# Adding the forgetting heads' mask on GpSimd instead of VectorE in an eight-core decoder-layer kernel

## The chip, the cores and the metric

The kernel runs on the eight cores of one Trainium2 chip. Each core computes 64 of the 512 tokens of a layer from start to end; the cores exchange nothing while they run. The time of an execution is device time in microseconds (us) of the slowest core. A span is the time from the first to the last instruction of one core in the profile.

## What is computed

One decoder layer in float32, cut to what matters here:

```python
h = rms_norm(x, attn_norm_g)
q_n, k/v for 3 branches, gates, q_f, k_f, v_f, f_l, m_a, m_b = split(h @ w_in)
y_nsa  = nsa_attention(...)          # 8 heads, 3 branches each: compressed, selected, window
log_f  = log_sigmoid(f_l + f_bias)   # forgetting heads: 8 heads
logits = q_f @ k_f.T * scale + (cum[t] - cum[s])
p      = masked_softmax(logits, s <= t)
y_fox  = p @ v_f
x = x + (sigmoid(m_a) * (y_nsa @ P_A) + sigmoid(m_b) * (y_fox @ P_B)) @ w_out
u, v = split(rms_norm(x) @ w_up)
x = x + (gelu(causal_dwconv3(u)) * v) @ w_down
out = rms_norm(x, final_norm_g)
```

With 512 tokens, d_model 2048 and d_ff 5632 nearly all bytes are weights: each core reads some 265 MB of them.

## The kernel before

**Tiling.** A core keeps 66 tokens of its own (64 and a halo of two) on the partitions for attention logits. Weights stream in halves of 128 x 1024. Each half is split into a high part (`w_hi`, ScalarE) and a low part (`w_lo`, VectorE: L1205 in the first stage, L1382 in the late stage), and TensorE multiplies with three products (L559 to L561) or two (L565, L566).

**Attention steps.** Attention is a list of 32 steps: 24 for the NSA heads, then 8 for the forgetting heads (`FOX`), one a head. The work of every engine is written out by hand, with semaphores between the engines. TensorE, for step a: one piece of the projection of the core's own columns, the scores of step a (L754 for a forgetting head), another piece, the transposes of the probabilities of step a - 1 (L764), further pieces, the value product of step a - 2 (L784). ScalarE copies the transposes (L1042) and the value product (L1048), takes the exponentials (L1052), makes `w_hi`, and copies finished projection results out of PSUM (L970). VectorE, for step a: normalizes the probabilities of step a - 1 (L1346, L1348 for a forgetting head, L1350 for the others), makes `w_lo` halves, adds the bias row to the scores and takes the maximum (L1367, L1375).

**Bias rows.** A step adds a 66 x 512 row (`row(i)`, in the tiles `bias` and `bias_h`) to its scores. There are 16 rows: 0 to 7 for the NSA heads, 8 to 15 for the forgetting heads, in five places (`ROWS`). GpSimd's queue loads them in a loop (L1533 to L1539): row i waits until row i - 5 has been read for the last time (`logit_ok`), then its DMA is issued. Rows 8 to 15 hold the decay of one head for all tokens, without the causal mask. The mask (`mask`, 66 x 512, loaded early by L1523) is added by VectorE: `fox_bias(h)` (L1323 to L1328) is called at the end of the logits of the step before (L1376, L1377), waits for the row to land, adds the mask in place and counts `foxb_ok`. The logits of a forgetting head wait for `foxb_ok` (L1365).

**After the loop** GpSimd's queue loads two more tensors (L1541, L1543), which the end of the attention output and the last norm need.

**What follows attention.** The late stage streams the weights of the branch products, `w_out`, `w_up` and `w_down` through up to 17 places in SBUF, in loads of 1 MB by SyncE. Some of these loads wait for attention: load 7 for the scores of forgetting head 3 (L531), load 8 for the value product of forgetting head 3 (L533), loads 12 and 15 for the last logits and the last value product (L540, L542).

Of the kernel before, what the change touches and what calls it, by code (L numbers as in the profile page):

```python
# [20 lines left out]
HEADS, GROUPS, BRANCHES = 8, 2, 3  # L21
HPG = HEADS // GROUPS
OWN, HALO = SEQ // CORES, 2
Q = OWN + HALO
# [110 lines left out]
STEPS = [(2 * p_ + i_, b_) for p_ in range(HEADS // 2) for b_ in (CMP, SLC, WIN) for i_ in range(2)] + [(h_, FOX) for h_ in range(HEADS)]  # L135
N_STEPS, N_NSA = len(STEPS), 3 * HEADS
# [62 lines left out]
ROWS, ROWS_FIXED = 5, 3  # L199


def row_loaded(i):
    return 16 * (i // ROWS + 1)


def row_free(i):
    return 6 * (i // 2) + 5 + i % 2 if i < HEADS else N_NSA + i - HEADS + 1
# [54 lines left out]
def build(nc, t_in):  # L262
    F32, F32R = mybir.dt.float32, mybir.dt.float32r
    ACT, ALU, AX = mybir.ActivationFunctionType, mybir.AluOpType, mybir.AxisListType
# [8 lines left out]
    def place(name, shape, dt=F32):  # L273
        size = 4 * int(np.prod(shape[1:]))
        off = used[0]
        used[0] += -(-size // 32) * 32
        assert BASE + used[0] <= 229376, (name, used[0])
        return at(name, off, shape, dt)
# [24 lines left out]
    mask = place("mask", [P, SEQ])  # L303
# [89 lines left out]
    def sem(name):  # L393
        return ctx.enter_context(nc.semaphore(name))


    xo_in, cols_in, fl_in, ident_in, tab_in, mask_in, w2_in, r_out = (
        sem(n) for n in ("xo_in", "cols_in", "fl_in", "ident_in", "tab_in", "mask_in", "w2_in", "r_out"))
    row_in = [sem(f"row_in{i}") for i in range(ROWS)]
    after_ps, after_ok, after_out, foxb_ok = sem("after_ps"), sem("after_ok"), sem("after_out"), sem("foxb_ok")  # L400
# [38 lines left out]
    def row(i):  # L439
        slot = i % ROWS  # L440
        return bias[0:Q, slot, :] if slot < ROWS_FIXED else bias_h[0:Q, slot - ROWS_FIXED, :]
# [722 lines left out]
    def _(dve):  # L1164
        V = nc.vector
# [154 lines left out]
        V.tensor_copy(kc[:], pb[0][:, 0:GROUPS * N_CMP])  # L1320
        V.tensor_copy(vc[0:N_CMP].rearrange("p g d -> p (g d)"), pb[1][0:N_CMP, 0:GROUPS * P]).then_inc(cmp_ok, 1)
        dve.wait_ge(gates_ok, 1)
        def fox_bias(h):  # L1323
            if h == 0:
                dve.wait_ge(mask_in, 48)
            i = HEADS + h
            dve.wait_ge(row_in[i % ROWS], row_loaded(i))
            V.tensor_tensor(row(i), row(i), mask[0:Q, :], ALU.add).then_inc(foxb_ok, 1)  # L1328

        def finish(a):  # L1330
            if a >= 3 and y_last(a - 3):

                c = a - 3
                dve.wait_ge(yh_ok, y_sum(c) + 1)
                high, low = (y[:, y_heads(c), :].rearrange("p h q -> p (h q)") for y in (y_hi, y_lo))
                V.tensor_tensor(low, pb[PV_BANK][:, 0:Q if STEPS[c][1] == FOX else 2 * Q], high.bitcast(F32), ALU.subtract).then_inc(y_ok, 1)
            if 1 <= a <= N_STEPS:

                h, b = STEPS[a - 1]
                s, r = st[0:Q, 2 + (a - 1) % 2:3 + (a - 1) % 2], st[0:Q, 4:5]  # L1340
                w = N_CMP if b == CMP else SEQ
                p = p_sb[0:Q, (a - 1) % 2, 0:w]
                dve.wait_ge(exp_done, a)
                if b == CMP:
                    link(V.tensor_scalar(s, s, 1.0e-30, None, ALU.max))
                link(V.reciprocal(r, s))  # L1346
                if b == FOX:
                    V.tensor_scalar(p, p, r, None, ALU.mult).then_inc(p_ok, 1)  # L1348
                else:
                    V.tensor_scalar(p, p, r, gates[0:Q, 3 * h + b:3 * h + b + 1], ALU.mult, ALU.mult).then_inc(p_ok, 1)  # L1350

        def logits(a):
            if a < N_STEPS:

                h, b = STEPS[a]
                m = st[0:Q, 5:6]
                dve.wait_ge(score_done, a + 1)
                if a >= 2:
                    dve.wait_ge(pt_done, a - 1)
                w = N_CMP if b == CMP else SEQ  # L1360
                if b == CMP:
                    dve.wait_ge(row_in[h % ROWS], row_loaded(h))
                added = row(h if b != FOX else HEADS + h)
                if b == FOX:
                    dve.wait_ge(foxb_ok, h + 1)  # L1365
                shift = added[:, CMP_BLOCK - 1::CMP_STRIDE] if b == CMP else added
                ins = V.tensor_tensor_reduce(out=p_sb[0:Q, a % 2, 0:w], in0=pb[SCORE_BANKS[a % 2]][0:Q, 0:w], in1=shift, scale=1.0,  # L1367
                                             scalar=-3.0e38, op0=ALU.add, op1=ALU.max, accum_out=m)
                ins.then_inc(logit_ok, 1)
                dve.wait_ge(logit_ok, a + 1)  # L1370
                if b == CMP:

                    V.tensor_scalar(st[0:Q, a % 2:a % 2 + 1], m, -1.0e20, -1.0, ALU.max, ALU.mult).then_inc(max_ok, 1)
                else:
                    V.tensor_scalar(st[0:Q, a % 2:a % 2 + 1], m, -1.0, None, ALU.mult).then_inc(max_ok, 1)  # L1375
                if N_NSA <= a + 1 < N_STEPS:  # L1376
                    fox_bias(STEPS[a + 1][0])  # L1377

        def late_low(n):
            dve.wait_ge(late_hi, n + 1)  # L1380
# [90 lines left out]
        for a in range(N_STEPS):  # L1471
            to, late_to = splits_to(a, 0), late_made(a, 0)
            mid = (n + to + 1) // 2
            finish(a)
            run(n, mid)
            logits(a)
            run(mid, to)
            late_run(m, late_to)
            n, m = to, late_to
# [27 lines left out]
    @block.gpsimd  # L1507
    def _(pool):
        pool.dma_start(onehot[:], t_in["onehot"]).then_inc(tab_in, 16)
        pool.wait_ge(tab_ok, 1)  # L1510
        pool.dma_start(tabx[0:REL_BUCKETS, :], t_in["rel_bias_table"]).then_inc(tab_in, 16)
        pool.wait_ge(x_in[3], 16)
        pool.dma_start(w_small[:], t_in["w_small"].rearrange("p (k n) -> p k n", k=KT)).then_inc(fl_in, 16)
        pool.dma_start(fb[:], t_in["fox_forget_bias"].to_broadcast([P, HEADS])).then_inc(fl_in, 16)
        pool.dma_start(tri[:], t_in["tri"]).then_inc(fl_in, 16)

        pool.wait_ge(r_ok, 1)
        pool.dma_start(r_dram.ap(), r_sb[:]).then_inc(r_out, 16)
        pool.dma_start(w2[:, 0, :], t_in["cmp_w2_k"][0]).then_inc(w2_in, 16)
        pool.dma_start(w2[:, 1, :], t_in["cmp_w2_v"][0]).then_inc(w2_in, 16)  # L1520
        for i in range(3):
            r0, r1 = 22 * i, 22 * i + 22
            pool.dma_start(mask[r0:r1, :], t_in["mask"][r0:r1, :]).then_inc(mask_in, 16)  # L1523
        pool.wait_ge(r_out, 16)

        def bias_row(h):
            return bass.AP(r_dram, h * R_LEN, [[1, Q], [1, SEQ]])

        pool.wait_ge(after_ok, 1)
        pool.dma_start(after_dram.ap(), after[:]).then_inc(after_out, 16)  # L1530
        pool.wait_ge(after_out, 16)
        pool.wait_ge(q_kept, 4)
        for i in range(2 * HEADS):  # L1533
            if i == ROWS_FIXED:
                pool.wait_ge(kv_used, ORD[LAST_HALF["key", N_KEY - 1]] + 1)
            if i >= ROWS:
                pool.wait_ge(logit_ok, row_free(i - ROWS))
            source = bias_row(i) if i < HEADS else bass.AP(after_dram, (i - HEADS) * SEQ, [[0, Q], [1, SEQ]])
            pool.dma_start(row(i), source).then_inc(row_in[i % ROWS], 16)  # L1539
        pool.wait_ge(merged_ok, 4)  # L1540
        pool.dma_start(xo_tok[0:Q, :], t_in["x_tok"]).then_inc(xt_in, 16)  # L1541
        pool.wait_ge(late_used, LATE_END["brb", 7] + 1)
        pool.dma_start(gfin[0:OWN, :], t_in["final_norm_g"].rearrange("(a n) -> a n", a=1).to_broadcast([OWN, D_MODEL])).then_inc(gf_in, 16)  # L1543
# [110 lines left out]
```

## Time and profile before

| | us |
|---|---|
| runs of the kernel | 1078.41 and 1139.47, median 1108.94 |
| the profiled execution | 1078.41 |
| its span (core 0, the slowest) | 1076.6 |
| TensorE busy | 986.5 (92%) |
| VectorE busy | 726.2 (67%) |
| ScalarE busy | 601.9 (56%) |
| GpSimd busy | 16.2 (2%) |

The time outside the span is 1.8 us. Busy time is a mean over stages with different limits. The NSA steps begin near 340 us, the steps of the forgetting heads run from about 533 to 572 us, the late stage follows. In the rows below a start is in us from the start of the span. In the chain of waits, which is followed back from the last instruction, each piece is what the end of the kernel waited for at that moment. "issue" is time in which an engine waited for nothing that the profile shows. In a timeline the bracket tells the idle time ahead of an instruction and which engine ended it.

### The profile page before, as it was taken

To read this page: it belongs to the slowest core of one execution; us is meant where nothing else is said; L and a number is where in the kernel's file an instruction comes from. 1 tells how busy PE (TensorE), PEld (TensorE's weight loads), DVE (VectorE), ACT (ScalarE), POOL (GpSimd) and SP (SyncE) were. 2 spreads that over 40 slices of the span, in tenths; PEclk is the share of its full clock that TensorE was granted. 3 is DMA by queue.
4 is the path that set the end of the run, shared out by engine and by line. 5 is a ranking of instruction groups with operands and counts; after the bars stand their busy time and mean duration, and the time that the engine had idled before them with its cause. 6 is when DMAs were issued, how large, how long until landed. Compare 5 with 4: busy or idle time off the path is not lost.

```text
span 1076.6 us, 11650 instructions; the slowest of 8 cores (1062.9 to 1076.6 us)
## 1 busy us (share of the span) xinstructions
PE 986.5 (92%) x4290; PEld 690.6 (64%) x4290; DVE 726.2 (67%) x988; ACT 601.9 (56%) x762; POOL 16.2 (2%) x34
## 2 busy tenths in 40 slices
PE   8889999999999999979998998899889998889874
PEld 5667787777777777645555565566566675556552
DVE  5861334243433444468887998798989999888887
ACT  6612423333332332356667877777776787667664
POOL 0010000000000000000000000000000000000000
PEclk9989999999999999989998999788887999899988
DMA  9632877466574444696889999999999999999991
GB/s 272 173 98 61 222 202 215 141 182 152 153 176 147 140 122 117 199 323 202 241 246 323 337 315 334 344 342 335 342 338 336 345 346 322 343 347 329 342 343 36
DMA packets 51399, 266.01 MB, mean 247 GB/s; under 512 B 6359, under 2 KB 6615, under 8 KB 31246
## 3 DMA queue, kind: packets, MB, share of 16 engines
q1 hardware_dynamic: 49696, 261.34, 76.8%
q0 software_dynamic: 1648, 3.94, 1.7%
q8 instruction: 34, 0.56, 0.2%
q14 instruction: 21, 0.17, 0.1%
HBM read 264.70 MB, written 0.56 MB: 246 GB/s over the span
## 4 chain that ended last, share of the span: by engine, by line
PE 59%; DMA 17%; DVE 15%; ACT 4%; issue 3%; SPq 1%; ACTq 0%; DVEq 0%
PE bank L559 13%; PE bank L561 13%; PE bank L560 13%; DMA ring<-in_w_up_v 9%; DVE w_lo L1382 8%; PE bank L635 4%; PE bank L637 4%; PE bank L636 4%; DMA ring<-in_w_own 4%; DMA ring_piece<-in_w_up_v 3%; ACT w_hi L1065 2%; DMA x<-in_x_all 2%; DVE conv L1420 1%; DVE w_lo L1205 1%; PE bank L598 1%
## 5 line engine op out<-in xcount | busy, mean ns | idle before, releaser
L1382 DVE TENSOR_TENSOR w_lo<-ring,w_hi 128x1024 fp32r<-128x1024 f32 x317 | 371.1, 1220 | 54.1 <-ACT w_hi L1065 52.9
L1065 ACT ACTIVATE w_hi<-ring 128x1024 fp32r<-128x1024 f32 x317 | 318.9, 1050 | 55.5 <-PE bank L561 28.4
L1205 DVE TENSOR_TENSOR w_lo<-ring,w_hi 128x1024 fp32r<-128x1024 f32 x152 | 183.6, 1221 | 191.6 <-ACT w_hi L957 190.6
L957 ACT ACTIVATE w_hi<-ring 128x1024 fp32r<-128x1024 f32 x152 | 157.0, 1054 | 204.7 <-PE bank L561 100.9
L559 PE MATMUL bank<-w_hi,ho 128*66 128x512 f32 x432 | 181.3, 420 | 8.5 <-DVE w_lo L1382 7.4
L561 PE MATMUL bank<-w_hi,ho 128*66 128x512 f32 x432 | 174.0, 403 | 0.0
L560 PE MATMUL bank<-w_lo,ho 128*66 128x512 f32 x432 | 173.9, 403 | 0.0
L559 PE MATMUL bank<-h_hi,w_hi 128*128 128x512 f32 x256 | 105.0, 410 | 10.1 <-DVE w_lo L1205 3.5
L565 PE MATMUL bank<-w_hi,a_st 128*128 128x512 f32 x176 | 84.6, 481 | 24.3 <-DVE w_lo L1382 23.3
L561 PE MATMUL bank<-h_hi,w_lo 128*128 128x512 f32 x256 | 102.5, 400 | 0.0
L560 PE MATMUL bank<-h_lo,w_hi 128*128 128x512 f32 x256 | 102.4, 400 | 0.0
L559 PEld LDWEIGHTS bank<-w_hi,ho 128*66 128x66 f32 x432 | 61.7, 143 | 54.0 <-DVE w_lo L1382 16.1
L561 PEld LDWEIGHTS bank<-w_hi,ho 128*66 128x66 f32 x432 | 61.6, 143 | 41.6 <-issue 1.2
L565 PE MATMUL bank<-w_hi,ho 128*128 128x512 f32 x176 | 77.2, 439 | 9.7 <-DVE w_lo L1382 9.6
L560 PEld LDWEIGHTS bank<-w_lo,ho 128*66 128x66 f32 x432 | 61.8, 143 | 37.3 <-issue 3.7
L566 PE MATMUL bank<-w_lo,a_st 128*128 128x512 f32 x176 | 79.7, 453 | 0.0
L635 PE MATMUL bank<-w_hi,h_hi 128*128 128x512 f32 x192 | 76.0, 396 | 1.8 <-DVE w_lo L1205 1.8
L637 PE MATMUL bank<-w_hi,h_lo 128*128 128x512 f32 x192 | 75.7, 394 | 0.0
L636 PE MATMUL bank<-w_lo,h_hi 128*128 128x512 f32 x192 | 75.6, 394 | 0.0
L566 PE MATMUL bank<-w_lo,ho 128*128 128x512 f32 x176 | 74.1, 421 | 0.0
L565 PEld LDWEIGHTS bank<-w_hi,a_st 128*128 128x128 f32 x176 | 39.9, 227 | 45.2 <-DVE w_lo L1382 37.9
L559 PEld LDWEIGHTS bank<-h_hi,w_hi 128*128 128x128 f32 x256 | 49.0, 191 | 25.9 <-issue 4.8
(227 smaller groups left out, 1009.4 us busy)
## 6 DMA issues: line engine op xcount, KB each, us to landing
ring<-in_w_own SPq DMA_DIRECT2D x96, 512.0 KB, 6.2
ring<-in_w_up_u SPq DMA_DIRECT2D x41, 1024.0 KB, 26.8
ring<-in_w_up_v SPq DMA_DIRECT2D x40, 1024.0 KB, 28.7
ring<-in_w_down SPq DMA_DIRECT2D x38, 1024.0 KB, 28.9
ring<-in_w_key SPq DMA_DIRECT2D x32, 512.0 KB, 5.9
ring<-in_w_out SPq DMA_DIRECT2D x15, 1024.0 KB, 23.1
ring<-in_w_val SPq DMA_DIRECT2D x24, 512.0 KB, 6.1
ring<-in_w_bra SPq DMA_DIRECT2D x8, 1024.0 KB, 12.0
```

Source lines behind the costliest of these rows:

```text
L559: mm(dst, l_hi, r_hi, start=first, stop=False)
L560: mm(dst, l_hi, r_lo, start=False, stop=False)
L561: return mm(dst, l_lo, r_hi, start=False, stop=final)
L565: mm(dst[:], both_parts, r_hi, start=first, stop=False)
L566: return mm(dst[:], both_parts, r_lo, start=False, stop=final)
L635: mm(bank[:], h_hi[:, kk, tk], w_hi[b][:, w], start=kk == 0, stop=False)
L636: mm(bank[:], h_hi[:, kk, tk], w_lo[b][:, w], start=False, stop=False)
L637: last = mm(bank[:], h_lo[:, kk, tk], w_hi[b][:, w], start=False, stop=kk == KT - 1)
L957: A(w_hi[b][:], ring1[slot][:], ACT.Copy).then_inc(kv_hi, 1)
L1065: A(w_hi[b][:], ring2_half(n), ACT.Copy).then_inc(late_hi, 1)
L1205: V.tensor_tensor(w_lo[b][:], ring1[ring1_slot(n)[0]][:], w_hi[b][:].bitcast(F32), ALU.subtract).then_inc(kv_lo, 1)
L1382: V.tensor_tensor(w_lo[b][:], ring2_half(n), w_hi[b][:].bitcast(F32), ALU.subtract).then_inc(late_lo, 1)
```

## The change

`fox_bias` moves from VectorE's program to GpSimd's. It is called in the loop that loads the rows, one row behind the loads: once the DMA of row i is issued, GpSimd waits for row i - 1 to land, adds the mask to it and counts `foxb_ok`. The last row's mask is added after the loop. The waits of the logits for `foxb_ok` stay.

```diff
-        def fox_bias(h):
-            if h == 0:
-                dve.wait_ge(mask_in, 48)
-            i = HEADS + h
-            dve.wait_ge(row_in[i % ROWS], row_loaded(i))
-            V.tensor_tensor(row(i), row(i), mask[0:Q, :], ALU.add).then_inc(foxb_ok, 1)
-
...
-                if N_NSA <= a + 1 < N_STEPS:
-                    fox_bias(STEPS[a + 1][0])
...
+        def fox_bias(i):
+
+            if i == HEADS:
+                pool.wait_ge(mask_in, 48)
+            pool.wait_ge(row_in[i % ROWS], row_loaded(i))
+            nc.gpsimd.tensor_tensor(row(i), row(i), mask[0:Q, :], ALU.add).then_inc(foxb_ok, 1)
+
...
             pool.dma_start(row(i), source).then_inc(row_in[i % ROWS], 16)
+            if i > HEADS:
+                fox_bias(i - 1)
+        fox_bias(2 * HEADS - 1)
         pool.wait_ge(merged_ok, 4)
```

## Rows read from the trace of the kernel before

**Rows 1.** Spans and granted TensorE clock of the cores: the slowest and the quickest.
```profile
core 0: 1076.6 us, clock 0.935
...
core 4: 1062.9 us, clock 0.944
```

**Rows 2.** Line L1328, the mask's additions on VectorE (ns min/median/max, first and last start).
```profile
L1328 DVE TENSOR_TENSOR bias_h<-bias_h,mask x4: 676/678/686, 533.1 to 558.0; 66x512 f32<-66x512 f32 x4
L1328 DVE TENSOR_TENSOR bias<-bias,mask x4: 676/676/679, 540.9 to 562.7; 66x512 f32<-66x512 f32 x4
```

**Rows 3.** Busy time by stretch of the forgetting heads' steps (GpSimd is POOL).
```profile
core 0: us, PE busy (x) PEld busy (x) DVE busy (x) ACT busy (x) POOL busy (x), PEclk, DMA share, GB/s
533.00:545.00 12.00, 9.82 (x51) 5.48 (x49) 9.63 (x21) 7.54 (x15) 1.58 (x3) 1.00 1.02 303
545.00:565.00 20.00, 20.00 (x112) 12.93 (x112) 18.60 (x43) 12.51 (x26) 0.53 (x1) 1.00 0.74 228
```

**Rows 4.** The chain of waits, 536 to 545 us.
```profile
536.69 0.60 DVE bias_h L1328
537.28 1.14 DVE w_lo L1205
...
538.53 0.49 DVE p_sb L1348
...
539.07 0.46 PE bank L764 x4
...
541.63 0.24 PE bank L561
...
541.90 0.02 ACT gate_m L970
...
543.02 0.71 ACT p_sb L1052 x2
```

**Rows 5.** Timeline of TensorE: transposes of forgetting heads 0, 1, 3 and 7.
```profile
539.07 0.46 PE L764 MATMUL bank<-ident,p_sb 66*128 66x66 f32 x4 [0.41 <-DVE p_sb L1348]
...
544.49 0.47 PE L764 MATMUL bank<-ident,p_sb 66*128 66x66 f32 x4 [1.77 <-DVE p_sb L1348]
...
552.72 0.41 PE L764 MATMUL bank<-ident,p_sb 66*128 66x66 f32 x4
...
570.88 0.70 PE L764 MATMUL bank<-ident,p_sb 66*128 66x66 f32 x4 [3.94 <-DVE p_sb L1348]
```

**Rows 6.** Timeline of VectorE in the same stretch.
```profile
534.02 0.16 DVE L1346 RECIPROCAL st<-st 66x1 f32<-66x1 f32 x1 [0.27 <-ACT p_sb L1052]
...
551.83 0.48 DVE L1348 TENSOR_SCALAR p_sb<-p_sb,st 66x512 f32<-66x512 f32 x1
...
557.22 0.68 DVE L1367 CUSTOM_DVE_ANT_0 p_sb<-bank,bias_h 66x512 f32<-66x512 f32 x1
...
564.46 0.69 DVE L1367 CUSTOM_DVE_ANT_0 p_sb<-bank,bias 66x512 f32<-66x512 f32 x1 [0.16 <-PE bank L754]
...
568.88 1.22 DVE L1382 TENSOR_TENSOR w_lo<-ring,w_hi 128x1024 fp32r<-128x1024 f32 x1 [2.41 <-ACT w_hi L1065]
```

**Rows 7.** Timeline of GpSimd: loads of rows 9, 11, 12, 13, 14 and 15.
```profile
508.36 0.53 POOL L1539 DMA_DIRECT2D bias_h<-after_dram x1 [17.29 <-DVE st L1367]
...
529.40 0.53 POOL L1539 DMA_DIRECT2D bias<-after_dram x1 [16.97 <-DVE st L1367]
533.25 0.53 POOL L1539 DMA_DIRECT2D bias<-after_dram x1 [3.32 <-DVE st L1367]
536.79 0.53 POOL L1539 DMA_DIRECT2D bias_h<-after_dram x1 [3.02 <-DVE st L1367]
541.05 0.53 POOL L1539 DMA_DIRECT2D bias_h<-after_dram x1 [3.73 <-DVE st L1367]
546.47 0.53 POOL L1539 DMA_DIRECT2D bias<-after_dram x1 [4.89 <-DVE st L1367]
```

**Rows 8.** From issue to landing: rows in bias_h, rows in bias (500 to 560 us), gfin.
```profile
DMA to landing us min/median/max: 6.9/8.2/8.9
...
DMA to landing us min/median/max: 4.6/7.1/7.6
...
DMA to landing us min/median/max: 14.4/14.4/14.4
```

**Rows 9.** Groups of instructions on VectorE: two that bound GpSimd's addition.
```profile
L1205 DVE TENSOR_TENSOR w_lo<-ring,w_hi 128x1024 fp32r<-128x1024 f32 x152 | 183.6, 1221 | 191.6 <-ACT w_hi L957 190.6
...
L1266 DVE TENSOR_REDUCE sums_own<-sq_own 128x66 f32<-128x1056 f32 x1 | 2.1, 2109 | 0.0
```

**Rows 10.** DMA queue's waits of SyncE, 530 to 580 us (us in total, times, longest).
```profile
SPq L486 <- PE bank L784: 19.5, 2, 10.3
```

## The prediction

> **What bounds the kernel now.** I read the spans first [rows 1]: the same program takes 1062.9 to 1076.6 us on the eight cores, so a change of a few us is smaller than what separates two cores that do the same work. Then the line that the change moves [rows 2]: eight additions of 0.68 us between 533 and 563 us, and nothing else. The question is thus what bounds these 30 us. By stretches [rows 3] VectorE works 9.63 of 12 us and then 18.60 of 20 us, which looks like the bound. But TensorE works 9.82 of 12 us and then 20.00 of 20: from 545 to 565 us it never stops, at full clock. An engine that never stops is the bound; VectorE beside it is only nearly full. Last I read the chain of waits and TensorE's timeline for the places where TensorE does stop. There are three ahead of transposes [rows 5]: 0.41 us at 539.07, 1.77 us at 544.49 and 3.94 us at 570.88. The chain [rows 4] holds one of the eight additions, the second (536.69, 0.60 us there, since the next instruction starts before its record ends). It stands ahead of a `w_lo` half and of the normalization (538.53) for which TensorE waits at 539.07.
>
> **What the change removes.** From VectorE's program go 8 additions, each worth the 0.60 us of the chain's piece [rows 4]: 8 x 0.60 = 4.8 us of VectorE's time. What of it lies on the path:
> - The first addition: the reciprocal after it starts only when ScalarE's exponential is done, after 0.27 us of idle time at 534.02 [rows 6]. Taken away, this wait grows. Worth 0.
> - The second: the half, the reciprocal and the normalization start 0.60 us sooner, so the transposes could start at 539.07 - 0.60 = 538.47. TensorE's own work ends at 539.07 - 0.41 = 538.66 [rows 5]. What is late next is TensorE itself, and the gain is 0.41 us.
> - The third stands ahead of the 1.77 us stop. There the chain goes from a matmul (L561, 541.63) to ScalarE's copy of its result (L970), the exponential (543.02) and the normalization [rows 4]; no addition is in it. Worth 0, but the whole piece moves with TensorE, 0.41 us earlier.
> - The fourth to the eighth lie beside 20.00 us of TensorE without a stop [rows 3]. Worth 0 while this cover lasts; were it gone, up to 5 x 0.60 = 3.0 us.
> - The stop of 3.94 us at 570.88: VectorE waits 2.41 us for ScalarE ahead of the half at 568.88 [rows 6], so VectorE had time to spare there. Worth 0.
>
> Sum: -0.41 us at the end of attention. Does the late stage keep it? One load of its weights waits 10.3 us for a value product of TensorE [rows 10]; TensorE comes 0.41 us sooner, so does the load. I count the 0.41 as kept.
>
> **What the change adds.** GpSimd gets 8 additions and 8 waits for a row to land. No row shows GpSimd adding anything. From below I take VectorE's 0.68 us for the same operation and shape [rows 2], from above the 2.11 us of the longest reduction [rows 9]. I use 1.22 us, the two-input operation of twice the length [rows 9], as the nearer of those two by its kind. By the Trainium skill, GPSIMD Engine Reference, section Performance versus the Vector engine, a GpSimd addition of 2048 elements takes 4497 ns; a quarter of it gives an estimate of 1.1 us, by which the sum would be the same.
>
> Behind each waiting addition stand the later loads of GpSimd's queue. The issue times of before [rows 7], the slowest landings (8.9 us for rows 9, 13 and 14 of the bias, 7.6 us for its rows 11, 12 and 15) [rows 8] and 1.22 us an addition give this. Rows 8, 9 and 10 are masked long before they are read. Row 11 lands at 529.40 + 7.6 = 537.0 and is masked at 538.2; only then row 13 is loaded (536.79 before), lands at 547.1. Row 12 lands at 540.85, is masked at 542.1; then row 14 is loaded (541.05 before), lands at 551.0. Row 13 is masked at 548.3; then row 15 is loaded (546.47 before), lands at 555.9. Row 14 is masked at 552.2, row 15 at 557.1. Row 13 is read at 557.22, row 15 at 564.46 [rows 6]: 8.9 and 7.4 us to spare. Loads up to 1.8 us later cost nothing. The two loads that follow the loop are wanted far later. VectorE's eight waits for `foxb_ok` remain and find it counted. Beside VectorE I cost the additions at nothing; if they hold it up, that is the first rival.
>
> **Result.** The profiled execution took 1078.41 us (span 1076.6 and 1.8 around it). 1078.4 - 0.4 = 1078.0 us. The median shown, 1108.94, is of two runs and lies 30.5 us above the profiled one; in proportion it would become 1108.5. My time is for an execution like the profiled one.
>
> **Rivals.**
> 1. *GpSimd and VectorE hold each other up* (slower). VectorE is busy 28.23 of 32 us in this stage [rows 3], so nearly every addition falls on VectorE at work, mostly on instructions that take two inputs from SBUF, such as `w_lo`. If GpSimd's addition makes such an instruction wait, VectorE may lose up to 1.22 us eight times, 9.8 us in all, in place of the 4.8 it gets back. It decides from a delay of 0.41 us on in the steps with little room: head 3's normalization ends at 551.83 + 0.48 = 552.31 and TensorE takes it at 552.72 [rows 5, 6]. If half of the eight additions hit such a step, TensorE loses 4 x (1.22 - 0.41) = 3.2 us: 1081.2; with all eight fully on the path 1078.0 + 9.8 = 1087.8. For it speaks how full VectorE is. Against it, an addition in the gap where VectorE waits for ScalarE, or behind TensorE's long stretch, costs nothing. The Trainium skill, SBUF — State Buffer, section Who interferes with whom, has the same mechanism as an exclusive lock: of a VectorE instruction with two SBUF inputs and a GpSimd instruction that reads SBUF the second waits until the first has ended. No row here shows GpSimd computing beside VectorE, so no row bears it out.
> 2. *The rows come too late* (slower). A mask waits for its row, and the next load stands behind it. With one landing time L for all rows and 1.22 us an addition row 15 is ready at 529.40 + 3 x L + 3 x 1.22, and it decides from L = 10.5 us on (564.46). The slowest landing here is 8.9 us, but the last load of this queue took 14.4 us [rows 8]: then row 15 is ready at 576.3, 11.8 us late, and the time 1078.4 + 11.8 = 1090.2.
> 3. *VectorE is the bound after all* (faster). Then all 4.8 us come back: 1073.6. For it speaks VectorE's share in [rows 3], against it TensorE's 20.00 of 20.
> 4. *The move does nothing at all*, as the 0.41 us go into the next stop: 1078.4, which no run here tells from my forecast.
>
> **How the numbers follow.** Forecast with rival 4: 0.56. Rival 1: 0.25. Rival 2: 0.05. Rival 3: 0.08. The rest, 0.06, is a run that differs for another cause, as the cores do among themselves [rows 1]. The range reaches from rival 3 (1073.6) to rival 1 (1087.8), with half of the 13.7 us between two cores on either side: 1067 to 1095. That leaves rival 2's far end and other causes outside. Faster or slower by over 2% (21.6 us; about what a measurement of this kernel can tell from no change) needs more than any case gives: on the slow side rival 2 reaches it from a landing of 17.7 us on (21.6 / 3 above 10.5). So faster 0.02, same 0.94, slower 0.04.
>
> **What would show it.** Right: the stop at 539.07 is gone or under 0.1 us, those at 544.49 and 570.88 stand (each some 0.4 us earlier), TensorE is without a stop for 20 us in between, VectorE's work in the stage falls by about 5 us and its idle time grows as much. `foxb_ok` never ends a wait, and row 15 is masked before 558 us. Wrong: `w_lo` or the normalization take over 1.3 and 0.6 us beside a GpSimd addition and TensorE's transposes wait for them in new places (rival 1); VectorE's logits wait for GpSimd (rival 2); the stage gets shorter by 3 us or more (rival 3).

## The result, and the profile after

| | us |
|---|---|
| changed kernel, median of 14 runs | 1101.36 (1096.95 to 1140.31) |
| kernel before, median of 12 runs on the same chip | 1099.75 (1077.47 to 1144.61) |
| ratio, first comparison | 1.0154 [1.0095, 1.0214] |
| ratio, changed kernel run again | 1.0033 [1.0018, 1.0049] |
| profiled execution of the changed kernel | 1098.56, span 1096.8 (core 6) |

The forecast was 1078.0 us, 0.4 less than before, in a range to 1095; the kernel took 1101.36 and is slower than before. Two things are in that number, and they have to be taken apart.

*The clock of the first stage.* The profiled execution is 20.2 us longer than the one of before, far more than eight additions can cost. In the first comparison an execution takes either some 1078 us or 1093 us and more, and the short kind came twice for the kernel before (1077.47, 1078.41) and never for the changed one, so this ratio says little about the change. Where the time goes shows between the cores of the changed kernel's profile. First the spans of two of them:

```profile
core 5: 1070.9 us, clock 0.961
core 6: 1096.8 us, clock 0.935
```

Then the windows of 90 to 240 us on core 5, and the same on core 6 (columns as in [rows 3]; the number ahead of the last two is the granted clock):

```profile
90.00:240.00 150.00, 149.12 (x730) 115.93 (x729) 53.83 (x52) 51.61 (x58) 0.50 (x1) 1.00 0.58 179
...
90.00:240.00 150.00, 149.50 (x667) 117.87 (x666) 46.57 (x46) 45.37 (x52) 0.50 (x1) 0.81 0.54 150
```

And the first load of bias rows on GpSimd's timeline, core 5 and core 6:

```profile
300.95 1.59 POOL L1537 DMA_DIRECT2D bias<-r_dram  x3 [169.67 <-ACT q_t L991]
...
322.33 1.58 POOL L1537 DMA_DIRECT2D bias<-r_dram  x3 [181.10 <-ACT q_t L991]
```

Both cores keep TensorE busy through the stretch, but core 6 has a clock of 0.81 there, does 667 matmuls where core 5 does 730, and reaches the bias rows 21.4 us later. The other cores go the same way: 0, 1 and 7 have 0.81 from 90 to 230 us, as core 6 has, and start this load at 319.85 to 322.09; 2, 3 and 4 have 1.00, as core 5 has, and start it at 302.28 to 303.68. On core 6 the load stands 205.5 us ahead of the first instruction that the change adds (527.86). So most of the 20 us were there before the change could act.

*The change itself.* For it I need a measure that begins after that stretch. On each core I take the time from the issue of row 8's load to the last logits, and call it D. Core 6 of the changed kernel has, in GpSimd's timeline and in the group of line L1360,

```profile
509.42 0.53 POOL L1537 DMA_DIRECT2D bias_h<-after_dram  x1 [3.31 <-DVE st L1360]
```

```profile
L1360 DVE DVE_READ_ACCUMULATOR2_ANT st<- x32: 74/78/84, 372.9 to 586.7; 66x1 f32 x32
```

so D = 586.7 - 509.42 = 77.3 us. Over the eight cores D is 78.45 us in the mean (76.78 to 80.16); before the change it is 75.49 (74.53 to 76.09). The four cores with the lower clock have 78.4 in the mean, the other four 78.5, so D does not carry the clock of the first stage. The steps around the change got 2.96 us longer, not 0.4 shorter. From the last logits to the end a core takes 510.4 us in the mean, 508.7 before; two further profiles, below, show no such difference (509.6 for the changed kernel, 509.5 for the one before).

Where the time goes shows on VectorE's timeline of core 6; the normalization is the line that ends in `p_sb`:

```profile
531.31 1.21 DVE L1205 TENSOR_TENSOR w_lo<-ring,w_hi 128x1024 fp32r<-128x1024 f32 x1
532.63 1.30 DVE L1343 TENSOR_SCALAR p_sb<-p_sb,st,gates 66x512 f32<-66x512 f32 x1
...
549.42 1.21 DVE L1205 TENSOR_TENSOR w_lo<-ring,w_hi 128x1024 fp32r<-128x1024 f32 x1
550.75 1.30 DVE L1343 TENSOR_SCALAR p_sb<-p_sb,st,gates 66x512 f32<-66x512 f32 x1
...
559.70 0.48 DVE L1341 TENSOR_SCALAR p_sb<-p_sb,st 66x512 f32<-66x512 f32 x1
...
573.01 1.27 DVE L1341 TENSOR_SCALAR p_sb<-p_sb,st 66x512 f32<-66x512 f32 x1
```

and beside it on GpSimd's timeline, which answers to [rows 7]:

```profile
531.50 0.53 POOL L1537 DMA_DIRECT2D bias<-after_dram  x1 [2.33 <-DVE st L1360]
532.04 1.61 POOL L1525 TENSOR_TENSOR bias_h<-bias_h,mask 66x512 f32<-66x512 f32 x1
549.62 0.53 POOL L1537 DMA_DIRECT2D bias<-after_dram  x1 [15.96 <-DVE st L1360]
550.15 1.61 POOL L1525 TENSOR_TENSOR bias<-bias,mask 66x512 f32<-66x512 f32 x1
...
565.83 2.07 POOL L1525 TENSOR_TENSOR bias_h<-bias_h,mask 66x512 f32<-66x512 f32 x1 [0.62 <-DMA bias_h<-after_dram]
...
572.72 1.28 POOL L1525 TENSOR_TENSOR bias_h<-bias_h,mask 66x512 f32<-66x512 f32 x1 [4.35 <-DMA bias_h<-after_dram]
575.11 1.46 POOL L1525 TENSOR_TENSOR bias<-bias,mask 66x512 f32<-66x512 f32 x1 [1.11 <-DMA bias<-after_dram]
```

Read the two side by side. A normalization alone takes 0.48 us (559.70), in the NSA steps 0.54. At 532.63, 550.75 and 573.01 an addition of GpSimd is already running, and the normalization takes 1.30, 1.30 and 1.27. It has no idle time in front: the wait is inside its own record. Five of the sixteen full-width ones from 509 to 587 us are held on this core, by 0.72, 0.76, 0.76, 0.94 and 0.79 us, 3.97 in all. The other order shows too: at 565.83 a `w_lo` had begun at 565.53, and the addition takes 2.07 us where alone it takes 1.26 to 1.31.

Over all eight cores of this profile 35 normalizations are held, and eight `w_lo` halves too, on cores 0, 2, 3, 4 and 5 (1.51 to 2.21 us). One of these on core 4, from GpSimd's, VectorE's and TensorE's timelines:

```profile
511.49 1.29 POOL L1525 TENSOR_TENSOR bias_h<-bias_h,mask 66x512 f32<-66x512 f32 x1 [1.04 <-DMA bias_h<-after_dram]
...
511.65 2.21 DVE L1205 TENSOR_TENSOR w_lo<-ring,w_hi 128x1024 fp32r<-128x1024 f32 x1
...
515.37 0.24 PE L761 MATMUL bank<-ident,p_sb 66*31 66x66 f32 x1 [1.77 <-DVE p_sb L1343]
```

The half delays VectorE's next instructions by 1.0 us, and TensorE's stop at the transposes behind them is 1.77 us, where before it is 0.8 on the same core.

The lines also show why it is mostly the normalization. The logits free a row, GpSimd issues the next load (0.53 us) and adds the previous row right behind it, if that row has landed, as at 527.86, 532.04 and 550.15 (no idle time ahead of the addition). VectorE meanwhile comes to the normalization, at 532.63 and 550.75 after one `w_lo` half, and finds the addition running. The other five additions of core 6 start when their row lands; two of them (554.97 and 572.72) start just ahead of a normalization. TensorE's timeline answers to [rows 5]:

```profile
529.52 0.46 PE L764 MATMUL bank<-ident,p_sb 66*128 66x66 f32 x4 [0.33 <-DVE p_sb L1343]
533.99 0.47 PE L764 MATMUL bank<-ident,p_sb 66*128 66x66 f32 x4 [1.58 <-DVE p_sb L1343]
...
552.11 0.47 PE L764 MATMUL bank<-ident,p_sb 66*128 66x66 f32 x4 [0.88 <-DVE p_sb L1343]
...
560.24 0.46 PE L764 MATMUL bank<-ident,p_sb 66*128 66x66 f32 x4
565.67 0.47 PE L764 MATMUL bank<-ident,p_sb 66*128 66x66 f32 x4 [1.77 <-DVE p_sb L1341]
...
574.34 0.46 PE L764 MATMUL bank<-ident,p_sb 66*128 66x66 f32 x4 [0.27 <-DVE p_sb L1341]
...
592.53 0.70 PE L764 MATMUL bank<-ident,p_sb 66*128 66x66 f32 x4 [3.94 <-DVE p_sb L1341]
```

The stop of 0.41 us at head 0's transposes (539.07 before) is gone at 560.24. Those of 1.77 and 3.94 us stand. Behind held normalizations there are new stops of 0.33 and 0.88 us in NSA steps and of 0.27 in a forgetting step, and one has grown to 1.58 us. Its counterpart on core 0 of before is

```profile
513.63 0.47 PE L764 MATMUL bank<-ident,p_sb 66*128 66x66 f32 x4 [0.67 <-DVE p_sb L1350]
```

In sum, TensorE's waits from 509 to 600 us on core 6 are

```profile
PE bank L764 <- DVE p_sb L1341: 6.0, 3, 3.9
PE bank L764 <- DVE p_sb L1343: 3.6, 4, 1.6
PE bank L761 <- DVE p_sb L1343: 0.7, 1, 0.7
PE bank L559 <- DVE w_lo L1205: 0.6, 2, 0.3
```

10.9 us in all. The same stretch of before (490 to 580 us, core 0) has 8.7:

```profile
PE bank L764 <- DVE p_sb L1348: 6.1, 3, 3.9
PE bank L764 <- DVE p_sb L1350: 1.5, 2, 0.8
PE bank L761 <- DVE p_sb L1350: 0.8, 1, 0.8
PE bank L559 <- DVE w_lo L1205: 0.3, 1, 0.3
```

The changed kernel waits 2.2 us more, and its D is 2.7 us longer (77.3 on core 6 for 74.6 on core 0 of before); the rest was not taken apart. The chain of waits of the changed kernel, 549 to 553 us, goes through such a normalization; the 0.61 us of "issue" are the piece of its record that the chain has no releaser for:

```profile
550.75 0.62 DVE p_sb L1343
551.37 0.61 issue
551.98 1.21 DVE w_lo L1205
```

### The profile page after: what moved, and what is told of

It is laid out like the page before. It is cut to its first block, busy times and chain, and to the rows that moved or that the text cites. A ratio compares the mean times of both kernels' runs of the same rounds, so it can differ in the third digit from the quotient of the medians.

```text
span 1096.8 us, 11652 instructions; the slowest of 8 cores (1070.9 to 1096.8 us)
## 1 busy us (share of the span) xinstructions
PE 994.3 (91%) x4290; PEld 695.3 (63%) x4290; DVE 725.1 (66%) x980; ACT 602.2 (55%) x762; POOL 27.9 (3%) x42
## 3 DMA queue, kind: packets, MB, share of 16 engines
q0 software_dynamic: 1648, 3.94, 1.5%
## 4 chain that ended last, share of the span: by engine, by line
PE 58%; DMA 17%; DVE 15%; ACT 5%; issue 4%; SPq 1%; ACTq 0%; DVEq 0%
PE bank L559 13%; PE bank L560 12%; PE bank L561 12%; DMA ring<-in_w_up_v 8%; DVE w_lo L1373 8%; PE bank L635 4%; PE bank L637 4%; PE bank L636 4%; DMA ring<-in_w_own 4%; DMA ring_piece<-in_w_up_v 3%; ACT w_hi L1065 3%; DMA x<-in_x_all 2%; DVE w_lo L1205 2%; PE bank L598 2%; DVE conv L1411 1%
## 5 line engine op out<-in xcount | busy, mean ns | idle before, releaser
L559 PE MATMUL bank<-h_hi,w_hi 128*128 128x512 f32 x256 | 107.8, 421 | 9.5 <-DVE cmp_tok L1219 3.4
L565 PE MATMUL bank<-w_hi,a_st 128*128 128x512 f32 x176 | 82.0, 466 | 29.9 <-DVE w_lo L1373 28.7
L560 PE MATMUL bank<-h_lo,w_hi 128*128 128x512 f32 x256 | 105.3, 412 | 0.0
L561 PE MATMUL bank<-h_hi,w_lo 128*128 128x512 f32 x256 | 105.1, 410 | 0.0
L565 PE MATMUL bank<-w_hi,ho 128*128 128x512 f32 x176 | 74.7, 424 | 10.9 <-DVE w_lo L1373 10.9
L635 PE MATMUL bank<-w_hi,h_hi 128*128 128x512 f32 x192 | 78.7, 410 | 1.4 <-DVE w_lo L1205 1.4
L637 PE MATMUL bank<-w_hi,h_lo 128*128 128x512 f32 x192 | 78.4, 408 | 0.0
L636 PE MATMUL bank<-w_lo,h_hi 128*128 128x512 f32 x192 | 78.4, 408 | 0.0
L566 PE MATMUL bank<-w_lo,a_st 128*128 128x512 f32 x176 | 77.5, 440 | 0.0
L566 PE MATMUL bank<-w_lo,ho 128*128 128x512 f32 x176 | 70.1, 398 | 0.0
```

The lines of the kernel that those rows point to most:

```text
L559: mm(dst, l_hi, r_hi, start=first, stop=False)
L560: mm(dst, l_hi, r_lo, start=False, stop=False)
L561: return mm(dst, l_lo, r_hi, start=False, stop=final)
L565: mm(dst[:], both_parts, r_hi, start=first, stop=False)
L566: return mm(dst[:], both_parts, r_lo, start=False, stop=final)
L635: mm(bank[:], h_hi[:, kk, tk], w_hi[b][:, w], start=kk == 0, stop=False)
```

## The experiments

Theory A: GpSimd's additions hold VectorE's instructions, and what a normalization loses TensorE loses; whatever is measured above that is TensorE's clock in the first stage, which can fall with any kernel. Theory B: the change itself lowers that clock, and this is all that it costs. Rival C: the waits for the rows and the order of GpSimd's queue cost it, not the additions. In the expectations F is the start of a core's first load of bias rows. Each kernel is judged by its ratio to the kernel before, run beside it, and by D.

**The kernel before, again.**

> The kernel before, unchanged. Measures: F, the start of the first bias row's load (304.10 us in the profiled run before on the slowest core, 299 to 304 on all eight; after the change 301 to 304 on four cores and 320 to 322 on the other four); D, from the issue of row 8's load to the last logits (before 74.5 to 76.1 us by core, mean 75.5; after 76.8 to 80.1, mean 78.4). Theory A (the change costs about 3 us in attention; what is measured above that is TensorE's clock in the first stage, which falls on some cores of a run whatever the kernel): ratio 0.995 to 1.005, D 75.5 within 0.3, and F near 320 on some cores of this kernel too. Theory B (the change itself lowers the clock of the first stage): F 299 to 304 on all cores, and the time near 1078 us.

Ratio 0.9992 [0.9973, 1.0011]. D 75.52 (74.48 to 76.19). Of its 12 executions two took 1076.81 and 1078.21 us, the rest 1093.78 to 1098.33: times near 1096 come without the change, against theory B. In the profile that was taken F is 300.5 to 302.8 on all cores, so the late F that theory A expected on some cores was not seen. The lower clock itself stands in the profile of this kernel that was read ahead of the prediction, in the late stage: from 700 to 790 us cores 0, 1, 4 and 5 have 0.79 to 0.81, the others 0.94 to 0.96. Core 0:

```profile
700.00:790.00 90.00, 84.60 (x335) 59.27 (x334) 81.33 (x103) 65.88 (x74) 0.00 (x0) 0.81 1.00 341
```

So the unchanged kernel has cores at 0.81 too. There it costs little: from the last logits to the end these four take 509.3 us in the mean, the other four 508.1. A mean clock over a whole span, 0.935 on this core of 1076.6 us and on core 6 of 1096.8, does not tell the two cases apart.

**The kernel before, a third time**, beside the later kernels.

> The kernel before, unchanged, for one more profile. Theory A (the clock of the first stage is drawn anew in each execution, whatever the kernel): D 75.5 within 0.3; F either 299 to 304 on all cores and a time near 1078, or F near 320 on some and a time of 1093 to 1100.

D 75.52 (74.5 to 76.2), F 301.1 to 302.9 on all cores, and 1082.78 us in the profiled execution, not near 1078 as theory A expected; the other two took 1100.72 and 1145.98. This run and the last three below were on another chip than the other four. From the last logits to the end a core takes 514.1 us in the mean here, and 508.7 and 509.5 in the two profiles of this kernel above. D does not differ between the chips. In each of the three profiles three cores have a D of some 74.5 us and five of some 76.1; what separates the two groups was not followed. The means are 75.49, 75.52 and 75.52 us. Two profiles of the changed kernel differ by 0.6, so I read differences of 1 us and more.

**The changed kernel, again.**

> The changed kernel, unchanged. Theory A: ratio 1.000 to 1.006 against the kernel before run beside it (3 of 1097 us are 1.003), D 78.4 within 0.5 us, cores with F of 301 to 304 and cores with F near 320 mixed. Theory B: ratio 1.012 to 1.020 and F near 320 on some cores in every run, while the kernel before shows none.

Ratio 1.0033 [1.0018, 1.0049], 3.6 us of 1078.4. D 77.86 (76.03 to 79.42), and here every core reaches the bias rows at 301.3 to 302.4. The early stage is as quick as before, the steps around the change are 2.4 us longer, and from the last logits to the end nothing differs (509.6, 509.5 before). Theory B falls: the kernel is slower with no core's clock down in the first stage. On the eight cores 42 normalizations and one `w_lo` are held.

**One column instead of 512.**

```diff
-            nc.gpsimd.tensor_tensor(row(i), row(i), mask[0:Q, :], ALU.add).then_inc(foxb_ok, 1)
+            nc.gpsimd.tensor_tensor(row(i)[:, 0:1], row(i)[:, 0:1], mask[0:Q, 0:1], ALU.add).then_inc(foxb_ok, 1)
```

> The changed kernel with GpSimd's additions cut to one column of each row (the mask is left out of the other 511). All waits, the order of GpSimd's queue and VectorE's relief stay. Theory A (GpSimd's addition holds up VectorE's normalization): D falls from 78.4 to 75.1 (75.5 of before less the 0.4 of the prediction), at most 75.5, and the normalizations beside GpSimd take 0.48 to 0.54 us again. Rival C (the waits and the order of the queue cost it, not the additions): D stays at 78 or more. Theory B: time as with the changed kernel.

Ratio 0.9974 [0.9937, 1.0012]; D 74.53 (73.88 to 75.55), 0.96 us less than before and 3.3 to 3.9 less than the changed kernel. The expectation was 75.1. All waits and all places in the queue are those of the changed kernel, so it isn't the wait for a row, nor the order of the loads: rival C falls. (Nor does VectorE wait for GpSimd at a semaphore anywhere from 485 to 600 us, on any core of any kernel here.) By groups, the additions of its core 7 (ns min/median/max):

```profile
L1525 POOL TENSOR_TENSOR bias_h<-bias_h,mask x4: 186/234/1283, 507.3 to 551.3; 66x1 f32<-66x1 f32 x4
L1525 POOL TENSOR_TENSOR bias<-bias,mask x4: 186/358/1359, 528.2 to 553.1; 66x1 f32<-66x1 f32 x4
```

its normalizations in the forgetting steps:

```profile
L1341 DVE TENSOR_SCALAR p_sb<-p_sb,st x8: 482/482/483, 536.2 to 568.0; 66x512 f32<-66x512 f32 x8
```

and TensorE's timeline, heads 0 and 1:

```profile
536.78 0.42 PE L764 MATMUL bank<-ident,p_sb 66*128 66x66 f32 x4
...
542.17 0.47 PE L764 MATMUL bank<-ident,p_sb 66*128 66x66 f32 x4 [1.77 <-DVE p_sb L1341]
```

No forgetting step's normalization is held, even with all eight additions in place; the two longest (1283 and 1359 ns) are GpSimd's own waits. What is left is the removal from VectorE alone. The stop of 0.41 us is gone, the one of 1.77 stands. Within each of the two groups of cores D falls by about 0.6 us (74.5 to 73.9, 76.1 to 75.55); the mean falls by more, as five cores are in the lower group here.

**The addition twice.**

```diff
+            nc.gpsimd.tensor_tensor(row(i), row(i), mask[0:Q, :], ALU.add).then_inc(fox1_ok, 1)
+            pool.wait_ge(fox1_ok, i - HEADS + 1)
             nc.gpsimd.tensor_tensor(row(i), row(i), mask[0:Q, :], ALU.add).then_inc(foxb_ok, 1)
```

> The changed kernel with each row's mask added twice on GpSimd, one addition after the other. Theory A: twice the time in which VectorE can be held up, D about 3 us longer than 78.4, some 81, unless the second addition falls beside work that it does not hold up (then 78.5 to 80); ratio up to 1.003 above that of the changed kernel. Rival C: D grows only if rows become late, which needs 7 us more than the 1.3 us added per row; D 78.4. Theory B: nothing changes in D.

Ratio 1.0051 [1.0017, 1.0085], D 80.11: 1.7 to 2.3 us more than the changed kernel. More of GpSimd's time costs more, but twice the additions don't cost twice: the changed kernel's additions cost 3.3 to 3.9 us of D over the one-column kernel, the second ones 1.7 to 2.3 on top. On core 7 six of the eight second additions take 2.48 to 2.50 us. They start during a held normalization and end some 1.15 us after the `w_lo` that follows it (522.84 us and 2.50 long, where that `w_lo` runs from 522.98 to 524.19), so there GpSimd is the one that waits.

**Both engines add.** VectorE keeps its additions; GpSimd adds the mask to a row that nobody reads any more, at the same places. The logits of a forgetting head wait for both.

```diff
+        def fox_idle(i):
...
+            pool.wait_ge(row_in[i % ROWS], row_loaded(i))
...
+            nc.gpsimd.tensor_tensor(rx_row[0:Q, :], rx_row[0:Q, :], mask[0:Q, :], ALU.add).then_inc(idle_ok, 1)
...
+            if i > HEADS:
+                fox_idle(i - 1)
+        fox_idle(2 * HEADS - 1)
```

> The kernel before (VectorE adds the masks), and GpSimd adds the mask eight more times at the places of the changed kernel, into a tile that nothing reads any more; the logits also wait for that addition. Separates the hold-up from VectorE's relief. Theory A: D, from the issue of row 8's load to the last logits, is that of before (75.5) plus the 3.3 to 3.9 us by which the changed kernel (77.9 and 78.4) stands above the one with additions of one column (74.5): 78.8 to 79.4; ratio about 1.003 to 1.005. If instead the changed kernel is long because VectorE's program lost the additions (another order of its work), D stays at 75.5.

Ratio 1.0046 [1.0029, 1.0063], D 79.29. GpSimd's share of the change, alone, costs 3.8 us of D; from the one-column kernel to the changed one it was 3.3 to 3.9. The two ways of taking it apart agree. On core 7 six normalizations are held (1.26, 1.30, 1.30, 1.27, 0.96, 1.16 us).

**The same additions at another moment.** GpSimd waits until VectorE comes to the logits of a step, so that an addition starts beside an instruction that reads one row and a PSUM bank.

```diff
+                if a >= 16:
+                    dve.sem_inc(go, 1)
...
+            at = {8: 17, 9: 20, 10: 23, 11: 24, 12: 26, 13: 27, 14: 29, 15: 30}[i]
+            pool.wait_ge(go, at - 15)
             nc.gpsimd.tensor_tensor(row(i), row(i), mask[0:Q, :], ALU.add).then_inc(foxb_ok, 1)
```

> The changed kernel, but GpSimd's addition waits until VectorE comes to the logits of a chosen later step (17, 20, 23, 24, 26, 27, 29, 30 for rows 8 to 15), so that it runs beside the logits' addition and maximum, which read PSUM and one row, instead of beside the normalization. Theory A, place decides: normalizations stay at 0.48 to 0.54 us, D 74.5 to 76.0, ratio 0.998 to 1.001. Where a w_lo half follows at once, GpSimd's 1.27 us reach some 0.4 us into it: if a VectorE instruction with two SBUF inputs is held up too, w_lo records of up to 1.65 us appear; if not, all stay at 1.21 to 1.23. If any addition on GpSimd costs, wherever it runs, D is 78.

Ratio 1.0001 [0.9981, 1.0021], D 75.37. The whole loss is gone with eight full additions on GpSimd, by their moment alone. No normalization is held on any core. GpSimd's and VectorE's timelines of its core 7:

```profile
556.09 1.94 POOL L1530 TENSOR_TENSOR bias_h<-bias_h,mask 66x512 f32<-66x512 f32 x1 [6.40 <-DVEq L1361]
```

```profile
555.68 1.21 DVE L1206 TENSOR_TENSOR w_lo<-ring,w_hi 128x1024 fp32r<-128x1024 f32 x1
556.82 0.68 DVE L1363 CUSTOM_DVE_ANT_0 p_sb<-bank,bias_h 66x512 f32<-66x512 f32 x1
...
557.61 1.51 DVE L1206 TENSOR_TENSOR w_lo<-ring,w_hi 128x1024 fp32r<-128x1024 f32 x1
...
559.57 0.48 DVE L1342 TENSOR_SCALAR p_sb<-p_sb,st 66x512 f32<-66x512 f32 x1
```

The addition first waits for the `w_lo` under way, runs beside the logits, which keep their 0.68 us, and then holds the next `w_lo` (1.51 in place of 1.21). The normalization behind it is at its 0.48 us; of the `w_lo` halves from 485 to 575 us five take 1.51 to 1.59, the others at most 1.23. What the additions cost here (75.37 - 74.53 = 0.84 us) is about what their removal from VectorE gave, and D is that of before.

**The same additions at the worst moment**, when the exponential ahead of the normalization is done.

```diff
+            at = {8: 17, 9: 20, 10: 23, 11: 24, 12: 26, 13: 27, 14: 29, 15: 30}[i]
+            pool.wait_ge(exp_done, at + 1)
             nc.gpsimd.tensor_tensor(row(i), row(i), mask[0:Q, :], ALU.add).then_inc(foxb_ok, 1)
```

> The changed kernel, but each addition waits for the exponential of the same chosen steps, after which VectorE normalizes, so that all eight additions start with a normalization. Theory A, place decides: about eight normalizations of 1.2 to 1.5 us in place of five to six, D 78.5 to 82. If place does not decide, D 78 as in the changed kernel.

Ratio 1.0062 [1.0044, 1.0079], D 80.28. All eight additions now hold a normalization, on every core (1.31 to 1.49 us on core 5). One pair, from GpSimd's timeline and from VectorE's, core 5:

```profile
568.16 1.27 POOL L1527 TENSOR_TENSOR bias<-bias,mask 66x512 f32<-66x512 f32 x1 [8.16 <-ACT p_sb L1052]
```

```profile
568.25 1.47 DVE L1341 TENSOR_SCALAR p_sb<-p_sb,st 66x512 f32<-66x512 f32 x1
```

The addition starts 0.09 us ahead and keeps its 1.27 us; the normalization ends with it at the earliest, 0.29 us later here. Side by side, in the order of D:

| kernel | D, us | against before | ratio |
|---|---|---|---|
| one column | 74.53 | -0.96 | 0.9974 |
| beside the logits | 75.37 | -0.12 | 1.0001 |
| before | 75.49, 75.52, 75.52 | | 0.9992 |
| changed | 78.45, 77.86 | +2.96, +2.37 | 1.0154, 1.0033 |
| both engines add | 79.29 | +3.80 | 1.0046 |
| twice | 80.11 | +4.62 | 1.0051 |
| at the normalization | 80.28 | +4.79 | 1.0062 |

But for the first comparison, the ratios follow D within their intervals; in the four slower kernels 1 us of D goes with 1.2 to 1.5 us of time (0.0033 x 1078.4 = 3.6 us for 2.37, 0.0062 x 1084.0 = 6.7 for 4.79, 1084.0 being the kernel before beside it on the other chip). That D is a mean over the cores, and the time that of the slowest one, may be the reason; it was not tried. None of these kernels beats the one before by more than its interval, and the order of the last three in the table is not shown, as they differ by 1 us in all.

## Why the prediction was wrong

**The step that failed** is the sentence "Beside VectorE I cost the additions at nothing". No row of the kernel before shows GpSimd adding anything, and an unknown cost was taken at zero and moved into a rival. The runs put 3.3 to 3.9 us of D in its place: both engines adding against before (+3.8), and changed against one column (+3.3 to +3.9). With the gain of the removal this makes the +2.4 to +3.0 of the changed kernel.

**Rival 1 was what happened**, by its mechanism: one engine waits for the other. Its time, 1081.2, lay 2.8 us above before, and the second comparison gives 3.6 us; it had a chance of 0.25. That its size is so near is in part luck. It took four victims that cost TensorE 1.22 - 0.41 = 0.81 us each in the steps of the forgetting heads; on core 6 five lose 0.72 to 0.94, and four of the five stand in NSA steps. The victim that it named, `w_lo`, is the smaller part: none on core 6 (1.21 to 1.23 us), eight over all cores of that profile, beside 35 normalizations, and one beside 42 in the second. The normalization, directly ahead of TensorE's transposes, stood among the prediction's signs of being wrong (over 0.6 us), and that sign came.

In the two profiles of the changed kernel 86 instructions of VectorE are held; in 83 the addition had started first, and in the other three it starts 0.02 to 0.07 us later. The rule that the prediction cited from the Trainium skill (SBUF — State Buffer, section Who interferes with whom) decides by who started first, and the trace agrees: normalization 0.48 to 1.27 behind an addition, addition 1.27 to 2.07 behind a `w_lo`. The same section of the Trainium skill counts tensor_scalar, which the normalization is, among the operations that can contend though they read one row, and says that an instruction with at most one SBUF input and outside such modes does not; the logits beside an addition, 0.68 us as ever, agree with that. One case goes the other way: with the addition twice, a second addition that starts during a held normalization, 0.13 us ahead of a `w_lo`, waits for both.

**The cover was read from the wrong stretch.** [Rows 3] show 533 to 565 us, where VectorE's additions stood. GpSimd adds when a row has landed and its queue comes to it, right behind the next load at the earliest, and [rows 7] had the load of row 9 at 508.36. On core 6 these steps lie 18.9 us later than before at the load of row 9 (527.23 for 508.36) and 21.7 at the last logits (586.11 for 564.46), so its additions from 527.86 to 576.57 answer to some 509 to 555 us of before. Four of the five held normalizations are in NSA steps (L1343); their counterparts of before stand at 509 to 534 us, nearly all ahead of [rows 3]. There TensorE's waits for the normalization rose from 1.5 to 3.6 us. In the stretch that answers to the 20.00 of 20 us the windows of core 6 have

```profile
567.00:587.00 20.00, 19.73 (x106) 12.28 (x105) 16.01 (x40) 12.23 (x25) 4.11 (x4) 1.00 0.61 205
```

TensorE still nearly never stops, and the 0.27 us that are missing are the stop at 574.34. The cover was real, but most of the held normalizations of this core were not under it.

**The removal came out near what was worked out.** The 0.41 us stop went, the stops of 1.77 and 3.94 us stood: that is 0.41 us predicted, and about 0.6 by groups of cores in the one-column kernel (0.96 in the mean). Whether the late stage keeps it, as the prediction counted, is not shown: that kernel's ratio, 0.9974 [0.9937, 1.0012], can't tell it. VectorE's work in the 20 us fell from 18.60 to 16.01 us. Rival 3 (4.8 us back) is out by that kernel's D, which gives back 0.96; its ratio alone, with an interval down to 0.9937, would not exclude it.

**The rows had room.** The last addition ends at 575.11 + 1.46 = 576.57 us, and the last logits read it at 586.1: 9.5 us to spare, where 7.4 were worked out. `foxb_ok` ended no wait of VectorE. Rival 2 is out. The addition alone takes 1.26 to 1.31 us for the 1.22 taken from [rows 9]. The estimate from the Trainium skill (GPSIMD Engine Reference, section Performance versus the Vector engine) was 1.1; the measurement decides.

**The range** was built on the one execution of 1078.41 us and on the 13.7 us between its cores. The prediction saw the median of 1108.94 and worked it out only in proportion. What cores of one execution can lose in the first stage (21.4 us between two cores here) was in neither term, so even the right mechanism would have given a range that ends too low, as rival 1's own 1081.2 shows beside the measured 1101.36.

**What stays open.** Why a core loses its clock in the first stage in one execution and not in another was not tried, and no profile of the kernel before shows one that does, only cores at 0.81 in the late stage. The 1.0154 is thus not taken apart in full: about 3.6 us of it are the change by the second comparison, the rest is put down to the clock by argument.

## What to carry to other kernels

Work moved to an idle engine is free only if it shares nothing with the busy one: before costing it at zero, write down what the busy engine runs at the moment when the moved work will really start, which is set by its queue and not by where the work stood before. Work that is queued right behind a DMA issue, and does not have to wait for more, starts at the event that released the DMA, the same point of every step, and meets the same instruction again: three of the eight additions on core 6 did, and all three held a normalization. Here shifting that point, with the same work, took D from 78 to 75.4 or to 80.3 us. And a forecast of a whole time needs the spread between executions of the unchanged kernel, not only that between cores of one.

## What the runs showed of the hardware

- Of VectorE and GpSimd one waited for the other, in 83 of 86 cases of VectorE in the changed kernel behind an addition that had started first, and the whole wait stood in the record of the one that waited: with eight additions at the normalization a 66x512 normalization took 1.31 to 1.49 us in place of 0.48 or 0.54; a 128x1024 `w_lo` took 1.51 to 2.21 us in the changed kernel in place of 1.21; a 66x512 addition of GpSimd took up to 2.58 us in the kernel that adds beside the logits, in place of 1.26. No idle time marks it; it is found by comparing one operation's durations along the timeline. An addition that started during a normalization waited also for the `w_lo` behind it, which started 0.13 to 0.14 us after the addition (the addition twice, core 7).
- An instruction of VectorE that reads one row and a PSUM bank was not held beside an addition: 0.68 us, at most 0.69 on all cores of the kernel that adds beside the logits.
- A 66x1 addition on GpSimd took 0.19 us at the least, a 66x512 one 1.26.
- In one execution TensorE's granted clock was 1.00 (the level of 2.4 GHz) on cores 2 to 5 from 90 to 230 us and 0.81 on cores 0, 1, 6 and 7, with the engine busy 139.12 and 140.00 of the 140 us. On core 6 it was 0.81 in each 10 us of that stretch, so it held between the levels of 1.2 and 2.4 GHz. In the two other profiles here with a clock below 1.00 in this stretch it was down on one pair of cores: 6 and 7 (the addition twice) and 4 and 5 (at the normalization). In the execution named first core 6 came to the bias rows 21.4 us later than core 5, ahead of anything that the change touches.
